# Attention probabilities turned by transposing transfers instead of identity products

## The edit

The identity products and the copies out of PSUM go away. SyncE starts two transposing transfers per step (one for each head of the pair) that read 512 columns of `PB` and write four 128 by 128 blocks of `PT`, both in SBUF. `PT` gets three buffers. The columns of `PB` are shifted so that each block begins at a fixed offset of 16 columns. The product with the values moves one pass later, and so does everything behind it. The four PSUM banks 4 to 7 now serve the values and the turned outputs. The exponential of step s now waits until both transfers of step s-2 have landed. The bias tiles are started from between the transfers, on the same queue.

```diff
-        PB = carve(SCR, 0, (128, 2, 2, 514), BF16)
+        PB = carve(SCR, 0, (128, 2, 2, 544), BF16)
...
-        PT = [carve(SCR, 15104, (128, 2, 512), BF16), SLOT2[:, 1544:2568].rearrange("p (h k) -> p h k", h=2)]
+        PT = [carve(SCR, 15232, (128, 2, 512), BF16)] + [SLOT2[:, o:o + 1024].rearrange("p (h k) -> p h k", h=2) for o in (1552, 2576)]
...
-            def turn_p(s):
-                for h in range(2):
-                    te.wait_ge(sem["exp"], 2 * s + h + 1)
-                    if s >= 1:
-                        te.wait_ge(sem[PT_AT[s - 1, h][0]], PT_AT[s - 1, h][1])
...
-                    for (o, m, d) in cols:
-                        i = mm(PS[4 + h][0:m, 128 * d:128 * d + 128], lhsT=PB[:, s % 2, h, o:o + m], rhs=IDB[:], start=True, stop=True)
-                    i.then_inc(sem["p_turn"], 1)
...
             def values(s):
                 kind, x, i, q = ASTEPS[s]
-                bi = 6 + s % 2
-                if s >= 2:
-                    te.wait_ge(sem["o_out"], s - 1)
+                bi = 4 + s % 4
+                pt = PT[s % 3]
+                if s >= 4:
+                    te.wait_ge(sem["o_out"], s - 3)
+                te.wait_ge(sem[f"pt{s % 3}"], 32 * (s // 3) + 32)
...
-            for s in range(NSTEP + 6):
+            for s in range(NSTEP + 7):
                 if s < NSTEP:
                     scores(s)
-                if 0 <= s - 2 < NSTEP:
-                    turn_p(s - 2)
                 q_products(6)
-                if 0 <= s - 3 < NSTEP:
-                    values(s - 3)
                 if 0 <= s - 4 < NSTEP:
-                    turn_o(s - 4)
+                    values(s - 4)
+                if 0 <= s - 5 < NSTEP:
+                    turn_o(s - 5)
                 q_products(6)
...
                 if s >= 2:
-                    se.wait_ge(sem["p_turn"], 2 * (s - 2) + h + 1)
+                    se.wait_ge(sem[f"pt{(s - 2) % 3}"], 32 * ((s - 2) // 3) + 32)
                     se.wait_ge(sem["sink"], s - 1)
...
-            def p_out(s, h):
-                se.wait_ge(sem["p_turn"], 2 * s + h + 1)
-                if s >= 2:
-                    se.wait_ge(sem["pv_mm"], s - 1)
-                for (rows, lo, hi) in ([(128, 0, 512)] if ASTEPS[s][0] == "p" else [(128, 0, 256), (16, 256, 512)]):
-                    i = act(out=PT[s % 2][0:rows, h, lo:hi], in_=PS[4 + h][0:rows, lo:hi], func=AF.Identity)
-                i.then_inc(sem["pt_act"], 1)
...
+            for s in range(NSTEP):
+                q = ASTEPS[s][3]
+                if s >= 3:
+                    sy.wait_ge(sem["pv_mm"], s - 2)
+                for h in range(2):
+                    sy.wait_ge(sem["exp"], 2 * s + h + 1)
+                    sy.dma_start_transpose(out=PT[s % 3][:, h, :].rearrange("p (a b) -> p a b", b=128), in_=PB[:, s % 2, h, 16:528]).then_inc(sem[f"pt{s % 3}"], 16)
+                if q + 2 < len(ABLOCKS) and (s + 1 == NSTEP or ASTEPS[s + 1][3] > q):
+                    sy.dma_start(out=STG[q % 2], in_=biasA[q + 2]).then_inc(sem[f"stg{q % 2}"], 16)
```

More of the change, by code:

```diff
@@ L196, with p_cols @@
 NSTEP = len(ASTEPS)
[L199 to L209, removed]
+def p_cols(s):
+    return (15, 336) if ASTEPS[s][0] == "p" else (15, 272)
 DMA_SEMS = ["slot0", "slot1", "slot2", "slot3", "ld_ct", "ld_vec", "ld_x0", "ld_x1", "ld_x2", "ld_x3", "ld_xp", "ld_w4", "ld_sel",
             "ld_stu", "ld_cache", "up0", "up1", "uf0", "uf1"] + [f"xr{i}" for i in range(12)] + \
-           ["st", "kvo0", "kvo1", "stg0", "stg1", "y"]
+           ["pt0", "pt1", "pt2", "st", "kvo0", "kvo1", "stg0", "stg1", "y"]
 PE_SEMS = ["n0_sum", "mod", "glu_mm", "conv_mm", "z_sum", "spread", "item_mm", "n_sum", "up_mm", "gate_mm", "kv_mm", "vt_mm", "q_mm",
-           "s_mm", "p_turn", "pv_mm", "o_turn"]
+           "s_mm", "pv_mm", "o_turn"]
 ACT_SEMS = ["silu_c", "n0_sq", "n0_std", "h0_act", "sig", "conv_out", "z_sq", "ln_std", "ln_copy", "ln_silu", "n_sq", "n_std", "hb_act",
-            "silu", "kv_out", "q_out", "exp", "pt_act", "o_out"]
+            "silu", "kv_out", "q_out", "exp", "o_out"]
 DVE_SEMS = ["consts", "ident", "chain", "n0_x", "h0_dve", "mod_free", "mod_vec", "scale", "glu", "dg", "z_copy", "ln_rstd", "ln_sub",
-            "ln_mul", "res", "n_rstd", "t1", "smp", "act", "vt_out", "att_init", "s_bias", "pt_dve", "o_norm", "gate_b", "y_out"]
+            "ln_mul", "res", "n_rstd", "t1", "smp", "act", "vt_out", "att_init", "s_bias", "o_norm", "gate_b", "y_out"]
 POOL_SEMS = ["hb_pool", "vs_ones", "sink", "x_bias"]
@@ L324, in build_nc @@
         VS = SLOT3[:, 2 * NKT:2 * NKT + 1040].rearrange("p (s w g c) -> p s w g c", w=2, g=4, c=65)
-        PB = carve(SCR, 0, (128, 2, 2, 514), BF16)
+        PB = carve(SCR, 0, (128, 2, 2, 544), BF16)
         SLOT2 = RING[:, 2, :]
-        SS = [carve(SCR, 4112, (128, 2, 386), F32), SLOT2[:, 0:1544].bitcast(F32).rearrange("p (h k) -> p h k", h=2)]
-        VT = carve(SCR, 10304, (128, 9, 260), BF16).rearrange("p i (g c) -> p i g c", c=65)
-        PT = [carve(SCR, 15104, (128, 2, 512), BF16), SLOT2[:, 1544:2568].rearrange("p (h k) -> p h k", h=2)]
-        STG = [carve(UBraw, 33792, (128, 2, 386), F32), carve(SCR, 7200, (128, 2, 386), F32)]
+        SS = [carve(SCR, 4352, (128, 2, 386), F32), SLOT2[:, 0:1544].bitcast(F32).rearrange("p (h k) -> p h k", h=2)]
+        VT = carve(SCR, 10528, (128, 9, 260), BF16).rearrange("p i (g c) -> p i g c", c=65)
+        PT = [carve(SCR, 15232, (128, 2, 512), BF16)] + [SLOT2[:, o:o + 1024].rearrange("p (h k) -> p h k", h=2) for o in (1552, 2576)]
+        STG = [carve(UBraw, 33792, (128, 2, 386), F32), carve(SCR, 7440, (128, 2, 386), F32)]
         MROW = carve(UBraw, 36880, (128, 386), BF16)
@@ L810, in scores @@
                 m.then_inc(sem["s_mm"], 1)
-            def turn_p(s):
-                for h in range(2):
-                    te.wait_ge(sem["exp"], 2 * s + h + 1)
-                    if s >= 1:
-                        te.wait_ge(sem[PT_AT[s - 1, h][0]], PT_AT[s - 1, h][1])
[L817 to L820, removed]
-                    for (o, m, d) in cols:
-                        i = mm(PS[4 + h][0:m, 128 * d:128 * d + 128], lhsT=PB[:, s % 2, h, o:o + m], rhs=IDB[:], start=True, stop=True)
-                    i.then_inc(sem["p_turn"], 1)
             def values(s):
                 kind, x, i, q = ASTEPS[s]
-                bi = 6 + s % 2
-                if s >= 2:
-                    te.wait_ge(sem["o_out"], s - 1)
+                bi = 4 + s % 4
[3 more added lines that the diff above has]
+                te.wait_ge(sem[f"pt{s % 3}"], 32 * (s // 3) + 32)
                 gp = x // 4 if kind == "p" else x
                 for h in range(2):
-                    te.wait_ge(sem[PT_AT[s, h][0]], PT_AT[s, h][1])
                     g = 2 * gp + h
@@ L838, in values @@
                             for v in range(2):
-                                m = mm(out, lhsT=PT[s % 2][:, h, 256 * v + 128 * j:256 * v + 128 * j + 128], rhs=VT[:, i + v, g, :],
+                                m = mm(out, lhsT=pt[:, h, 256 * j + 128 * v:256 * j + 128 * v + 128], rhs=VT[:, i + v, g, :],
                                        start=v == 0, stop=v == 1)
                         else:
-                            mm(out, lhsT=PT[s % 2][:, h, 128 * j:128 * j + 128], rhs=VS[:, j, 0, g, :], start=True, stop=False)
-                            m = mm(out, lhsT=PT[s % 2][0:16, h, 256 + 128 * j:384 + 128 * j], rhs=VS[0:16, j, 1, g, :], start=False, stop=True)
+                            mm(out, lhsT=pt[:, h, 256 * j:256 * j + 128], rhs=VS[:, j, 0, g, :], start=True, stop=False)
+                            m = mm(out, lhsT=pt[0:16, h, 256 * j + 128:256 * j + 256], rhs=VS[0:16, j, 1, g, :], start=False, stop=True)
                 m.then_inc(sem["pv_mm"], 1)
@@ L848, in turn_o @@
                 for j in range(2):
-                    i = mm(PS[6 + s % 2][:, 128 * j:128 * j + 128], lhsT=OB[:, s % 2, 128 * j:128 * j + 128], rhs=IDB[:], start=True, stop=True)
+                    i = mm(PS[4 + s % 4][:, 128 * j:128 * j + 128], lhsT=OB[:, s % 2, 128 * j:128 * j + 128], rhs=IDB[:], start=True, stop=True)
                 i.then_inc(sem["o_turn"], 1)
-            for s in range(NSTEP + 6):
+            for s in range(NSTEP + 7):
                 if s < NSTEP:
                     scores(s)
-                if 0 <= s - 2 < NSTEP:
-                    turn_p(s - 2)
                 q_products(6)
-                if 0 <= s - 3 < NSTEP:
-                    values(s - 3)
                 if 0 <= s - 4 < NSTEP:
-                    turn_o(s - 4)
+                    values(s - 4)
+                if 0 <= s - 5 < NSTEP:
+                    turn_o(s - 5)
                 q_products(6)
@@ L1200, in biased @@
                 i.then_inc(sem["s_bias"], 1)
-            def p_out(s, h):
-                ve.wait_ge(sem["p_turn"], 2 * s + h + 1)
-                if s >= 2:
-                    ve.wait_ge(sem["pv_mm"], s - 1)
```

(33 more changed lines are left out.)

## What the kernel has to compute

```python
def sink_attention(q, k, v, bias, valid, sinks):
    s = jnp.einsum('bnqhgd,bnkhd->bnhgqk', q, k, preferred_element_type=jnp.float32) * (HEAD_DIM ** -0.5)
    s = s + bias
    if valid is not None:
        s = jnp.where(valid, s, -jnp.inf)
    sink = jnp.broadcast_to(sinks.astype(jnp.float32).reshape(N_KV_HEADS, GROUP, 1, 1), s.shape[:-1] + (1,))
    p = jax.nn.softmax(jnp.concatenate([s, sink], axis=-1), axis=-1)[..., :-1]
    return jnp.einsum('bnhgqk,bnkhd->bnqhgd', p.astype(v.dtype), v)
```

## Where the time went without the edit

| what | value |
|---|---|
| median time | 3208.14 us (3207.01 to 3208.27) |
| profiled execution: time | 3216.98 us |
| profiled execution: span of its slowest core | 3215.9 us |
| TensorE busy in the span | 2987.3 us (93%) |
| ScalarE busy in the span | 674.4 us (21%) |
| VectorE busy in the span | 1139.2 us (35%) |
| first and last identity product of the probabilities (start) | 1896.8 us, 2094.5 us |
| first matmul after attention | 2099.92 us |

### Its profile

The page is one execution under the profiler, slowest core; times in us unless marked ns, Lnnn a source line. Parts: engine busy times, 40 slices in busy tenths (PEclk is TensorE's granted clock), DMA queues, the critical chain, the costliest instruction groups (busy, mean ns, idle before and its releaser), DMA issues.

```text
span 3215.9 us, 56531 instructions; the slowest of 8 cores (3194.5 to 3215.9 us)
## 1 busy us (share of the span) xinstructions
PE 2987.3 (93%) x21786; PEld 1803.7 (56%) x21786; DVE 1139.2 (35%) x2846; ACT 674.4 (21%) x1413; POOL 343.1 (11%) x514
## 2 busy tenths in 40 slices
PE   1299997999999999999999999999999999999997
PEld 0055554555555555555555556666666666666664
DVE  0443333643134022140321747725132322131417
ACT  1132223532000000000001568924100000000012
POOL 0000000641000000000000113401000000000000
PEclk9599998999999999999999999999999999999999
DMA  9967766555776677777774222242443544454453
GB/s 195 191 108 128 142 126 116 150 101 90 128 125 111 113 128 131 127 125 123 125 130 79 44 60 61 56 79 54 79 69 56 89 77 75 71 79 71 75 79 109
DMA packets 78916, 327.80 MB, mean 102 GB/s; under 512 B 20848, under 2 KB 39920, under 8 KB 44464
## 3 DMA queue, kind: packets, MB, share of 16 engines
q0 software_dynamic: 41200, 283.66, 51.5%
q1 hardware_dynamic: 37456, 40.53, 4.4%
HBM read 593.06 MB, written 10.19 MB: 188 GB/s over the span
## 4 chain that ended last, share of the span: by engine, by line
PE 85%; DVE 4%; DMA 4%; ACT 3%; issue 2%; another core or an unknown queue 1%; SPq 0%; POOL 0%; DVEq 0%; ACTq 0%; POOLq 0%
PE ps L651 20%; PE ps L676 20%; PE ps L660 20%; PE ps L618 5%; PE ps L762 3%; PE ps L522 3%; PE ps L518 3%; PE ps L492 2%; DMA X<-xT 2%; DMA UBraw<-UBraw 2%; PE ps L458 1%; PE ps L822 1%; PE ps L585 1%; PE ps L566 1%
## 5 line engine op out<-in xcount | busy, mean ns | idle before, releaser
L651 PE MATMUL ps<-HB,RING 128*128 128x384 bf16 (+2 forms) x4224 | 713.9, 322 | 5.7 <-ACT SCR L1400 3.6
L660 PE MATMUL ps<-HB,RING 128*128 128x384 bf16 (+2 forms) x4224 | 712.4, 322 | 0.0
L676 PE MATMUL ps<-UBraw,RING 128*128 128x384 bf16 (+2 forms) x4224 | 689.2, 322 | 1.4 <-DVE X L1038 0.4
L651 PEld LDWEIGHTS ps<-HB,RING 128*128 128x128 bf16 x4224 | 410.7, 98 | 273.4 <-issue 26.4
L676 PEld LDWEIGHTS ps<-UBraw,RING 128*128 128x128 bf16 x4224 | 409.7, 98 | 263.8 <-issue 19.0
L660 PEld LDWEIGHTS ps<-HB,RING 128*128 128x128 bf16 x4224 | 413.7, 98 | 254.9 <-issue 1.3
L1126 DVE TENSOR_TENSOR UBraw<-ps,SCR 128x384 bf16<-128x384 f32 (+2 forms) x264 | 144.4, 547 | 1163.7 <-PE ps L660 1159.0
L1034 DVE SCALAR_TENSOR_TENSOR X<-ps,MOD,X 128x384 f32<-128x384 f32 (+1 forms) x672 | 395.3, 594 | 423.2 <-PE ps L676 272.6
L1400 ACT ACTIVATE SCR<-ps 128x384 f32<-128x384 f32 (+2 forms) x264 | 127.4, 483 | 1749.9 <-PE ps L651 1749.8
L1547 POOL DMA_DIRECT2D RING<-wgu x88 | 47.0, 534 | 1117.3 <-PE ps L660 664.7
L518 PE MATMUL ps<-HB,RING 128*128 128x416 bf16 (+1 forms) x768 | 141.2, 337 | 16.1 <-ACT HB L1271 15.7
(11 more groups left out here) (153 smaller groups left out, 2075.7 us busy)
## 6 DMA issues: line engine op xcount, KB each, us to landing
RING<-wmod POOLq DMA_DIRECT2D x96, 1024.0 KB, 13.6
RING<-wgu POOLq DMA_DIRECT2D x88, 1024.0 KB, 8.6
RING<-wdn POOLq DMA_DIRECT2D x40, 1024.0 KB, 8.6
RING<-wpw POOLq DMA_DIRECT2D x24, 1024.0 KB, 15.6
RING<-wqkv POOLq DMA_DIRECT2D x10, 1024.0 KB, 8.6
X<-xT SPq DMA_DIRECT2D x4, 2368.0 KB, 55.0
RING<-wo POOLq DMA_DIRECT2D x8, 1024.0 KB, 8.2
X<-xT SPq DMA_DIRECT2D x8, 768.0 KB, 4.7
```

Of the source, the lines that this page charges most:

```text
L651: m = mm(PS[i][:, 0:n], lhsT=w[:, k, 0:128], rhs=hv(k, lay, t), start=k == 0, stop=k == KC - 1)
L660: m = mm(PS[2 + i][:, 0:n], lhsT=w[:, k, 128:256], rhs=hv(k, lay, t), start=k == 0, stop=k == KC - 1)
L676: m = mm(PS[bi][:, 0:N], lhsT=w[:, jj, 128 * (n % 4):128 * (n % 4) + 128], rhs=ACTR[:, (G % 2) * 8 + jj, o:o + N], start=jj == 0, stop=jj ...
```

## Expected

The prediction took TensorE to bound attention before and the transfers after: 48 us more from transfers, up to another 55 from weight loads, about 70 us longer expected, so 3280 us, range 3168 to 3430.

## On the chip

New time over old: 1.0138, so slower.

The changed kernel is slower: the ratio of its time to that of the kernel before is 1.0138 (95% interval 1.0112 to 1.0164), which is 44 us on 3208.2 us. Three executions took 3248.15, 3249.30 and 3260.21 us; the last of these is the profiled one, with a span of 3259.1 us. A fourth, at 3410.97 us, in which one die ran at a lower clock, is left out of the ratio.

A forecast was written before the change was run, and what follows sets the result against it.

The forecast's parts named there:

- TensorE binds before, and taking the identity products off it gives back at most 45 us: Attention steps: TensorE busy 78.26 of 80 us; without identity products a step falls from 3.13 to about 2.5 us.
- A transfer costs 1.9 us, 512 packets at 60 ns: Attention transfers on one queue: two per step take 3.9 us against 3.13 us, making the stage 48 us longer.
- The weight loads on the same engines add up to 55 us: Attention stage: weight loads hold the DMA engines for 0.28 of the time, adding up to 55 us where transfers bind.
- the sum: Attention stage: 48 us from the transfers and up to another 55 us from weight loads; about 70 us longer expected.
- The loop of exponential, landing and exponential: Attention: exponential of step s awaits step s-2's transfers; under two of the old steps only while landing takes under about 4 us.
- TensorE loses its clock when it waits: Attention: a waiting TensorE may drop its clock, as at the end of the stage before (0.67); no time given.
- the first term: Attention stage: two transfers per step at 3.9 us, 255 us for the stage, 48 us more than before.

## Looking back

### Why the prediction was right in direction and range, and what it mis-sized

The main cause is the transfers themselves, in two ways. First, they collide with the weight loads: when the seven weight loads that fall into the attention steps were cut to one sixteenth, 37 of the 44 us of loss went away (ratio to the kernel before 1.0023), while the same cut changed nothing in the kernel before (1.0004). Second, the second transfer of each step takes back what the identity products gave: with the loads cut and only one transfer a step the kernel was 26 us faster than before (0.9919), 33 us better than with two. Two starts a step hold the queue for 2.6 us, which is also the step that TensorE reached with one transfer, so nothing is left to make up for a late landing. The starts alone, 132 at about 1.3 us, are an estimated 172 us of the 199.6 us that the scores of the 66 steps took with the loads cut and two transfers; the chain of waits that ended last also went through landings there, for about 51 us. The runs do not separate the full queue from this round trip.

- TensorE binds before, and taking the identity products off it gives back at most 45 us: borne out. With one transfer a step and the weight loads cut the scores of the 66 steps ran in 173.3 us instead of 198.6, 2.6 us a step where 2.5 had been named as the floor, TensorE was busy 76.87 of 80 us, and the kernel was 26 us faster than before.
- A transfer costs 1.9 us, 512 packets at 60 ns: this step failed. The number of packets was about right (544), but an undisturbed one took 18.9 ns, not 60; the 60 ns came from other transfers of that queue, with 1.1 KB a packet. A transfer holds the engines 0.64 us. What takes its time is the start: it holds the queue 1.19 us, the next one follows after 1.26 to 1.35 us, and with one block in place of four it still took at least 1.13 us. Two per step make 2.6 us and not 3.9. So the stage is not 48 us longer by the transfers alone; with the weight loads cut to one sixteenth the kernel was 7 us slower than before.
- The weight loads on the same engines add up to 55 us: right in kind, too large. They cost 37 us. The mechanism was not the one in the sum, an even share of the engines, but that a transfer which meets a 1 MB load lands when the load is over, 8.4 to 9.5 us after its start and not 2.5.
- The loop of exponential, landing and exponential holds while a landing stays under about 4 us: right. Undisturbed landings of 2.5 us fit into it, those under a load do not, and a third buffer for the probabilities alone took 15 us off (1.0091). Even with the loads cut, landings of up to 5.6 us were left.
- TensorE loses its clock when it waits: seen, 0.91 in the middle of the stage and 0.50 in the last passes. The query products took 334 ns in the mean instead of 315. Its part in the time was not isolated.

Both terms of the sum, 48 us and up to 55 us, were too large; the forecast was 72 us later than before, and 44 were measured. That the direction came out is in part luck: with the measured 2.6 us for two transfers in place of 3.9, against the 3.13 us of a step before, the first term would have spoken for a faster kernel, and the loss came through the landings. A smaller cost was not in the prediction: the bias tiles now stand in the queue behind the transfers. VectorE waited 10.5 us once for a tile in the changed kernel, after the single step of the first sample block, and never in the kernel before; with the weight loads cut it waited 7.2 us there. No run isolated this wait.

Turning both heads with one start per step, which the runs suggest, was not tried.

### What to carry to other kernels

Count the starts of a transfer and not only its bytes: a queue that is given two starts of 1.2 us in every step of 2.6 us has no reserve. That it therefore cannot catch up after a delay is the likely reading of these runs, not shown by one of them. A transfer that stands inside a short loop of waits must be sized for its landing under the heaviest load that shares the DMA engines, here 9 us and not 2.5. Taking work off the binding engine is worth what the next bound leaves of it, so price the replacement by the engine or queue that has to start it, and by the wait for its landing.

### What the runs showed of the hardware

A transposing transfer within SBUF held its queue for 1.13 us or more, whether it turned one block of 128 by 128 or four (median 1.20 us where nearly half turned one block, 1.19 us where all turned four). The Trainium skill, page "VectorE: DVE Perf Modes", section "The three transpose paths", gives 1309 ns for one such block by a DMA. Here four blocks in one transfer landed 2.5 us after the start in the median, not after four times that figure.

Undisturbed, a transfer of 128 KB took 0.64 us of all 16 DMA engines, which is about 205 GB/s while they work, and 96 GB/s with the pauses between the starts. The Trainium skill, page "Advanced Engine Details and Errata", section "X-Bar Transpose (TRN2)", expects 350 to 400 GB/s; these transfers did not reach it.

A transfer that met a 1 MB load on the other queue landed 0.5 to 2.1 us after the load did, in all ten landings of over 7 us that stand in the chains of two kernels: six with three transfers started meanwhile, four with two. The Trainium skill, page "DMA: Bandwidth & Descriptors", section "Queues, rings and completion order", says that the write which raises a semaphore lands only after every earlier write of that engine, across its queues. That would fit, but no run here shows it.
